# Long convolution by transforms at odd frequencies on mirrored token sums, spread between half steps of two projections

**Trace summary.** The page is one execution under the profiler, slowest core; times in us unless marked ns, Lnnn a source line. Parts: engine busy times, 40 slices in busy tenths (PEclk is TensorE's granted clock), DMA queues, the critical chain, the costliest instruction groups (busy, mean ns, idle before and its releaser), DMA issues.

```text
span 2759.5 us, 33814 instructions
## 1 busy us (share of the span) xinstructions
PE 2661.8 (96%) x13289; PEld 2184.7 (79%) x13289; DVE 1867.9 (68%) x2464; ACT 1304.6 (47%) x1682; POOL 24.9 (1%) x47
## 2 busy tenths in 40 slices
PE   4899999999999999999999999999999999999998
PEld 2499888777888888787786788888888888888886
DVE  6988857866778889888877556756554554455445
ACT  2445535445445677776532243444444434443443
POOL 1000000000000000000000000000000000000000
PEclk9899999999999999999999999999999999999999
DMA  9998765617778999999354354554555656555553
GB/s 340 401 368 297 289 237 196 214 43 264 271 262 282 315 367 367 359 372 361 136 181 186 127 187 161 192 196 149 204 181 184 198 183 196 186 193 189 192 191 120
DMA packets 179882, 643.94 MB, mean 233 GB/s; under 512 B 11099, under 2 KB 11180, under 8 KB 136856
## 3 DMA queue, kind: packets, MB, share of 16 engines
q1 hardware_dynamic: 171648, 593.53, 60.8%
q0 software_dynamic: 5248, 29.83, 2.9%
q10 hardware_dynamic: 2840, 18.56, 1.8%
HBM read 634.49 MB, written 7.39 MB: 233 GB/s over the span
## 4 chain that ended last, share of the span: by engine, by line
PE 75%; DMA 10%; DVE 9%; ACT 4%; issue 2%; ACTq 0%; SPq 0%; DVEq 0%
PE ps L2013 73%; DMA raw<-in_stream 7%; DVE w_lo L1147 4%; ACT w_hi L634 2%; DMA under_r<-in_stream 1%; DVE raw L1223 1%; DMA arena<-in_filt_w 1%; DMA arena<-in_stream 1%; PE ps L2177 0%; ACT arena L784 0%; ACT arena L655 0%; PE ps L2646 0%; DVE ps L1367 0%; DVE under_r L1241 0%; DVE arena L1935 0%
## 5 line engine op out<-in xcount | busy, mean ns | idle before, releaser
L1147 DVE TENSOR_TENSOR w_lo<-raw,w_hi 128x1024 fp32r<-128x1024 f32 x968 | 1171.8, 1223 | 678.9 <-ACT w_hi L634 671.6
L634 ACT ACTIVATE w_hi<-raw 128x1024 fp32r<-128x1024 f32 x968 | 1012.6, 1058 | 1057.7 <-PE ps L2013 970.0
L2013 PE MATMUL ps<-w_hi,r_two 128*128 128x512 f32 x2368 | 754.3, 395 | 12.4 <-DVE w_lo L1147 4.9
L2013 PE MATMUL ps<-w_hi,h_two 128*128 128x512 f32 x2432 | 755.8, 390 | 4.5 <-DVE w_lo L1147 3.0
L2013 PE MATMUL ps<-h_two,w_hi 128*128 128x256 f32 (+1 forms) x2048 | 551.5, 342 | 3.8 <-DVE w_lo L1147 3.6
L2013 PEld LDWEIGHTS ps<-w_hi,r_two 128*128 128x128 f32 x2368 | 447.2, 189 | 116.6 <-DVE w_lo L1147 17.3
L2013 PEld LDWEIGHTS ps<-w_hi,h_two 128*128 128x128 f32 x2432 | 456.6, 188 | 101.9 <-DVE w_lo L1147 4.0
L2013 PE MATMUL ps<-w_lo,h_two 128*128 128x512 f32 x1216 | 473.3, 389 | 0.0
L2013 PE MATMUL ps<-w_lo,r_two 128*128 128x512 f32 x1184 | 463.5, 392 | 0.0
L2013 PE MATMUL ps<-h_two,w_lo 128*128 128x256 f32 x1536 | 433.1, 282 | 0.0
L2013 PEld LDWEIGHTS ps<-h_two,w_hi 128*128 128x128 f32 x2048 | 354.3, 191 | 48.9 <-issue 5.9
(11 more groups left out here) (335 smaller groups left out, 1397.1 us busy)
## 6 DMA issues: line engine op xcount, KB each, us to landing
raw<-in_stream SPq DMA_DIRECT2D x516, 1024.0 KB, 5.7
under_r<-in_stream SPq DMA_DIRECT2D x58, 512.0 KB, 6.1
arena<-in_mod_units ACTq DMA_DIRECT2D x16, 1024.0 KB, 5.5
arena<-in_stream SPq DMA_DIRECT2D x25, 512.0 KB, 6.1
under_h<-in_stream SPq DMA_DIRECT2D x13, 512.0 KB, 5.6
filters<-arena POOLq DMA_DIRECT2D x4, 1280.0 KB, 10.5
arena<-filters POOLq DMA_DIRECT2D x2, 1280.0 KB, 8.0
under_r<-filters POOLq DMA_DIRECT2D x2, 1280.0 KB, 10.7
```

What stands on the lines that cost most here:

```text
L634: act.activation(dst, src, ACT.Copy).then_inc(hi_ready, 1)
L1147: dve.tensor_tensor(low, src, high, ALU.subtract).then_inc(lo_ready, 1)
L2013: return pe.matmul(o, a, b, start=start, stop=stop)
```

**Old kernel.**

- time, median of 3: 2770.56 us (2763.93 to 2773.86)
- profiled execution, span: 2759.5 us
- PE busy: 2661.8 us (96%)
- PE weight loads: 2184.7 us (79%)
- VectorE (DVE) busy: 1867.9 us (68%)
- ScalarE (ACT) busy: 1304.6 us (47%)
- GpSimd (POOL) busy: 24.9 us (1%)
- HBM traffic: 233 GB/s over the span

**Task.**

```python
def _long_conv(z, k_f, bias):
    zf = jnp.fft.rfft(z, n=2 * L, axis=1)
    y = jnp.fft.irfft(zf * k_f[None], n=2 * L, axis=1)[:, :L]
    return y + z * bias.astype(F32)

def _hyena_mixer(p, conv_w, conv_b, k_f, bias):
    pp = jnp.pad(p, ((0, 0), (1, 1), (0, 0)))
    p = pp[:, :-2] * conv_w[0] + pp[:, 1:-1] * conv_w[1] + pp[:, 2:] * conv_w[2] + conv_b
    v, x1, x2 = jnp.split(p, 3, axis=-1)
    z = v.astype(F32)
    z = x1.astype(F32) * _long_conv(z, k_f[:, 0], bias[0])
    z = x2.astype(F32) * _long_conv(z, k_f[:, 1], bias[1])
    return z.astype(p.dtype)
...
        proj = jnp.einsum('bsd,de->bse', h, w_in[l])
        p_hy, p_sgu, g_hy, g_sgu = jnp.split(proj, split_pts, axis=-1)
        y_hy = _hyena_mixer(p_hy, short_conv_w[l], short_conv_b[l], k_f, hyena_bias[l])
        y_sgu = _sgu_mixer(p_sgu, sgu_ln_g[l], sgu_ln_b[l], sgu_w_s[l], sgu_b_s[l])
        merged = (jax.nn.sigmoid(g_hy) * jnp.einsum('bsc,cd->bsd', y_hy, w_branch_hyena[l])
                  + jax.nn.sigmoid(g_sgu) * jnp.einsum('bsc,cd->bsd', y_sgu, w_branch_sgu[l]))
```

**Change tried.** Both transforms are taken at odd multiples of a base frequency in place of the even ones, and on sums and differences of token t and token 255-t. GpSimd forms these (`fold`) behind the short convolution. A forward transform is then 4 matmuls of 128x128 by 128x512, an inverse one 4. The spectral products are taken with operands of 128x1024 on VectorE, and GpSimd adds their parts and those of the gate's products. The blocks do not stand alone any more: tables give the half step of sgu_u and sgu_v ahead of which each part is issued. All turned pairs are copied by ScalarE, where VectorE copied every other one. sgu_u keeps two PSUM banks in place of four, sgu_v uses banks 0 to 3 in place of 4 to 7. The result is turned back from half step 27 on; its second half is turned by a matmul with a flipped identity. A filter's spectrum has four parts in place of five.

```diff
+LAST_TURNS = {2: 10, 4: 11}
+FORWARD_AT, INVERSE_AT = {1: 0, 5: 1, 12: 2, 16: 3}, {7: 0, 10: 1, 18: 2, 21: 3}
+FILTERED_AT = {2: (0, 0), 3: (0, 1), 6: (1, 0), 7: (1, 1), 13: (2, 0), 14: (2, 1), 17: (3, 0), 18: (3, 1)}
+GATE_AT = {8: (0, 0), 9: (0, 1), 11: (1, 0), 12: (1, 1), 19: (2, 0), 20: (2, 1), 22: (3, 0), 23: (3, 1)}
+FLIP_AT, YHY_AT = 24, 27
...
-    ang = 2 * math.pi * np.outer(n, n) / (2 * T)
-    cos, sin = np.cos(ang), -np.sin(ang)
-    alt = (-1.0) ** n
-    zs = sin.copy(); zs[:, 0] = alt
-    c0 = cos[:, :P].copy(); c0[:, 0] = alt
-    ic = cos * 2 / (2 * T); ic[0] = 1 / (2 * T)
-    inv_s = sin * 2 / (2 * T); inv_s[0] = alt / (2 * T)
+    freq = math.pi * (2 * np.r_[0:T:2, 1:T:2] + 1) / (2 * T)
+    ang = np.outer(n, freq)
     rows = lambda m: m.reshape(TH, P, -1).transpose(1, 0, 2).reshape(P, -1).astype(f)
-    dft_k = np.concatenate([rows(cos), rows(sin), rows(c0)], 1)
-    dft_z = np.concatenate([rows(cos), rows(zs), rows(ic), rows(inv_s)], 1)
+    dft_k = np.concatenate([rows(np.cos(ang)), rows(-np.sin(ang))], 1)
+    mid = np.outer(n[:P] + 0.5, freq)
+    plus, minus = np.cos(mid) + np.sin(mid), np.cos(mid) - np.sin(mid)
+    blocks = [m[:, c:c + P] for m in (plus, minus) for c in (0, P)]
+    dft_z = np.concatenate(blocks + [m.T / (2 * T) for m in blocks], 1).astype(f)
...
-        dftz = at(2560, 4, 2, T)
-        prods = at(4608, 2, 512)
-        kfs = [at(0, 5, 512), under_r[:, 1, 0:2560].rearrange("p (a n) -> p a n", a=5)]
-        yrs = [at(12288, 4, 512), under_r[:, 0, 0:2048].rearrange("p (a n) -> p a n", a=4)]
+        fold = under_r[:, 1, :].rearrange("p (s n) -> p s n", s=16)
+        dft_fwd, dft_inv, flip = at(12288, 4, P), at(13824, 4, P), at(12288, P)
+        kfs = [under_r[:, 0, b * UNIT:(b + 1) * UNIT].rearrange("p (a n) -> p a n", a=2) for b in range(2)]
+        vspec = [under_r[:, 1, q * CH:(q + 1) * CH] for q in range(2)]
+        prods = under_r[:, 1, 2 * CH:4 * CH].rearrange("p (a n) -> p a n", a=2)
+        gated4 = at(4096, 4, 512)
...
+            for n in range(24):
+                pool.wait_ge(sem("conv_out"), n + 1)
+                if n >= 16:
+                    pool.wait_ge(sem("seq_t"), (n - 16) // 2 + 1)
+                low, high = cvT[:, n, 0:P], backward(cvT[:, n, P:T], P)
+                if n < 16:
+                    pool.tensor_tensor(fold[:, n % 16, 0:P], low, high, ALU.add)
+                    pool.tensor_tensor(fold[:, n % 16, P:T], low, high, ALU.subtract).then_inc(sem("folded"), 1)
+                else:
+                    pool.tensor_copy(fold[:, n % 16, P:T], high).then_inc(sem("folded"), 1)
+                if n == 1:
+                    load("ld_dftz", (dft_fwd.rearrange("p a n -> p (a n)"), d["dft_z"][:, 0:512]),
+                         (dft_inv.rearrange("p a n -> p (a n)"), d["dft_z"][:, 512:1024]))
+                    load_filter(0)
+                    load_filter(1)
+
+            def filter_sums(b):
+
+                q = b % 2
+                cut = slice(q * 512, (q + 1) * 512)
+                pool.wait_ge(sem("product"), 4 * b + 2)
+                pool.tensor_tensor(vspec[q], vspec[q], prods[:, 1, :], ALU.add).then_inc(sem("filtered"), 1)
+                pool.wait_ge(sem("product"), 4 * b + 4)
+                pool.tensor_tensor(seq[:, 0, :, cut], seq[:, 0, :, cut], prods[:, 0, :].rearrange("p (h n) -> p h n", h=2),
+                                   ALU.subtract).then_inc(sem("filtered"), 1)
+
+            def gate_sums(b):
+
+                q = b % 2
+                cut = slice(q * 512, (q + 1) * 512)
+                pool.wait_ge(sem("gate_mul"), 2 * b + 2)
+                pairs = ((0, 3, ALU.add), (2, 1, ALU.add)) if b < 2 else ((0, 1, ALU.add), (2, 3, ALU.subtract))
+                for h, (u, v, op) in enumerate(pairs):
+                    pool.tensor_tensor(seq[:, 0, h, cut], gated4[:, u, :], gated4[:, v, :], op).then_inc(sem("gate_add"), 1)
+            filter_sums(0)
+            load_filter(2)
+            filter_sums(1)
+            load_filter(3)
+            gate_sums(0)
+            gate_sums(1)
+            filter_sums(2)
+            filter_sums(3)
+            gate_sums(2)
+            gate_sums(3)
...
-            def seq_out(n):
-
-                dve.wait_ge(sem("seq_t"), n + 1)
-                dve.tensor_copy(seq_pair(n), bank_pair(n)).then_inc(sem("seq_even"), 1)
-
             def hyena_step(g, i, k):
                 conv_step(g, i, k)
                 if i == 0 and k in (4, 6):
                     x1_row(k // 2 - 2)
-                n, rest = divmod(8 * i + k - 10, 4)
-                if rest == 0 and n % 2 == 0 and 0 <= n < 10:
-                    seq_out(n)
             phase("hyena", hyena_step, unrolled=True)
-            seq_out(10)
-
-            def filtered(b):
-
-                kf, yr = kfs[b % 2], yrs[b % 2]
-                dve.wait_ge(sem(f"ld_kf{b % 2}"), 16 * (b // 2 + 1))
-                if b >= 2:
-                    dve.wait_ge(sem("inv_mm"), 2 * (b - 1))
-                for ft in range(2):
-                    re, im = ps[:, ft, :], ps[:, 2 + ft, :]
-                    ka, kb, kc_ = kf[:, ft, :], kf[:, 2 + ft, :], kf[:, 4 if ft == 0 else 1, :]
-                    dve.wait_ge(sem("spec_mm"), 4 * b + 2 + 2 * ft)
-                    for (u, v, op, dst, part) in ((ka, kb, ALU.subtract, yr[:, ft, :], prods[:, 0, :]),
-                                                  (kb, kc_, ALU.add, yr[:, 2 + ft, :], prods[:, 1, :])):
-                        dve.tensor_tensor(dst, re, u, ALU.mult)
-                        ch(dve.tensor_tensor(part, im, v, ALU.mult))
-                        dve.tensor_tensor(dst, dst, part, op).then_inc(sem("spec_ready"), 1)
-
-            def gated(b):
+
+            def filtered(b, part):
+
+                q = b % 2
+                u, v = ps[:, 2:4, :], ps[:, 4:6, :]
+                real, imag = (kfs[q][:, a, :].rearrange("p (h n) -> p h n", h=2) for a in range(2))
+                if part == 0:
+                    dve.wait_ge(sem(f"ld_kf{q}"), 16 * (b // 2 + 1))
+                    dve.wait_ge(sem("spec_mm"), 4 * b + 2)
+                    if b >= 2:
+                        dve.wait_ge(sem("inv_mm"), 2 * b - 2)
+                    dve.tensor_tensor(vspec[q].rearrange("p (h n) -> p h n", h=2), u, imag, ALU.mult).then_inc(sem("product"), 1)
+                    dve.wait_ge(sem("spec_mm"), 4 * b + 4)
+                    if b:
+                        dve.wait_ge(sem("filtered"), 2 * b)
+                    dve.tensor_tensor(prods[:, 1, :].rearrange("p (h n) -> p h n", h=2), v, real, ALU.mult).then_inc(sem("product"), 1)
+                else:
+                    dve.tensor_tensor(seq[:, 0, :, q * 512:(q + 1) * 512], u, real, ALU.mult).then_inc(sem("product"), 1)
+                    dve.tensor_tensor(prods[:, 0, :].rearrange("p (h n) -> p h n", h=2), v, imag, ALU.mult).then_inc(sem("product"), 1)
+
+            def gated(b, part):
 
                 o, q = divmod(b, 2)
-                cut = slice(q * 512, (q + 1) * 512)
-                for lt in range(TH):
-                    dve.wait_ge(sem("inv_mm"), 2 * b + lt + 1)
-                    dve.tensor_tensor(seq[:, 0, lt, cut], ps[:, 4 + 2 * (b % 2) + lt, :], seq[:, 1 + o, lt, cut], ALU.mult)\
-                        .then_inc(sem("conv_step"), 1)
-            for b in range(4):
-                filtered(b)
-                if b:
-                    gated(b - 1)
-            gated(3)
-
-            def u_step(g, i, k):
-
-                if k % 2:
-                    done(g, k)
-                    add_halves(uT[:, 4 * i + k // 2, :], k // 2)
-                c = 8 * i + k - 3
+                if part == 0:
+                    dve.wait_ge(sem("inv_mm"), 2 * b + 2)
+                    if b:
+                        dve.wait_ge(sem("gate_add"), 2 * b)
+                by = seq[:, 1 + o, part, q * 512:(q + 1) * 512].unsqueeze(1).broadcast_to([P, 2, 512])
+                dve.tensor_tensor(gated4[:, 2 * part:2 * part + 2, :], ps[:, 6:8, :], by, ALU.mult).then_inc(sem("gate_mul"), 1)
+
+            def conv_parts(s):
+
+                if s in FILTERED_AT:
+                    filtered(*FILTERED_AT[s])
+                if s in GATE_AT:
+                    gated(*GATE_AT[s])
+                if s == FLIP_AT:
+                    last = ident[:, P - 1:P]
+                    turned = bass.AP(tensor=last.tensor, offset=last.offset, ap=[list(last.ap[0]), [-1, P]])
+                    dve.tensor_copy(flip, turned).then_inc(sem("gate_mul"), 1)
+
+            def yhy_low(s):
+
+                c = s - YHY_AT - 2
                 if 0 <= c < 8:
                     dve.wait_ge(sem("yhy_hi"), c + 1)
                     dve.tensor_tensor(r_lo[:, c, :], ps[:, 4 + c % 4, 0:T], r_hi[:, c, :].bitcast(F32), ALU.subtract)\
                         .then_inc(sem("yhy_split"), 1)
+
+            def u_step(g, i, k):
+
+                conv_parts(8 * i + k)
+                if k % 2:
+                    done(g, k)
```

(183 more changed lines are left out.)

15 lines of the change are left out of this document (5 added, 10 removed).

**After the run.** The edit saved 1.1% of the run time.

The changed kernel takes 2739.56 us (median of 4 runs, 2736.59 to 2739.77), the kernel before in the same comparison 2767.24 us (4 runs, 2762.62 to 2773.86). The ratio is 0.9892, interval 0.9874 to 0.9909: faster, clear of the noise, by 27.7 us of medians or 1.1%.

A forecast was written before the change was run, and what follows sets the result against it. TensorE was taken to set the time: 61.7 - 28 = 33.7 us off the path, about 1.2 us of last turns and 2 us of waits back, net about 30 us, giving 2740 us, range 2727 to 2757 us.

The forecast's parts named there:

- The separate block costs 61.7 us: Transforms between the hyena projection and the next: 61.7 us without weight work on TensorE, 64 matmuls being 56 us.
- the other 6 us: Rest of the separate transform block beside its matmuls: turns, VectorE products and the first tile's convolution, 6 us.
- Halving brings 28 us back on the path: Transforms: mirrored sums halve the matmuls from 64 to 32, which still cost 28 us on TensorE's path.
- spreading takes the rest off: Transforms between half steps: VectorE's products and last turns run beside projection work; with halving, 33.7 us leave the path.
- About 2 us of short waits: u and v projections: sharing two PSUM banks for u, then v on the same ones, costs an estimated 2 us.
- The last turns: End of the transforms: the two last turns come back on the path, about 1.2 us.
- GpSimd's folds and sums have time enough: Transforms: GpSimd's work, unpriced, has two to four half steps of about 2.8 us each before TensorE asks.
- the risk that they hold VectorE up: Transforms, hyena turns, weight splits: slow GpSimd sums make them wait, some 40 us, ending at 2781 us; chance of slower 0.03.
- VectorE's products fit: Transform stretch: 24 products, about 29 us, fit beside 32 weight splits, 39 us, within about 118 us.
- The spectrum left out of the opening brings nothing: Opening: dropping the fifth filter spectrum gains nothing, as the chain there runs over the stream's DMA.

**Why the prediction was right, and where its sum was not.**

The time that was forecast, 2740 us, was met within half a microsecond, with a net gain of about 30 us forecast and 27.7 us measured between medians. The main cause of the gain is the one named: 32 fp32 matmuls of 512 columns fewer on TensorE, which is the engine that sets the time. With the changed kernel's 32 issued twice, it took 2765.21 us, where the kernel before had 2766.25 us beside it: all of the gain was gone. The stretch from the end of the expert stage to the first write of the merged branches, called the stage below, was 396.4 us before and 373.7 us after the change, 22.7 us less. With the matmuls doubled it was 400.9 us, 27.2 us longer than after the change, or 0.85 us a matmul.

- **The separate block costs 61.7 us, of which 56 are matmuls.** Right: the block's span was read from the trace, and 0.88 us a matmul is close to the 0.85 that doubling measured. Among the other 6 us the prediction names the convolution of the first tile; in the trace it is that of the last tile, for which TensorE waited 1.8 us ahead of the last turns.
- **Halving brings 28 us back on the path, spreading takes the rest off.** The halving is right in its size; spreading took off about as much as it put back. The spatial product (the sgu mixer's product over the tokens, behind both projections) began 27.5 us earlier into the stage, close to the 28 us of matmuls alone. The kernel with the matmuls doubled, still spread, began it 371.1 us into the stage and the kernel before 371.4: spreading 64 matmuls gives nothing (2765 us against 2766 of before in time). With 32 matmuls in a block of their own the median gain is 8 us (2758 us; three of eight runs gained 18 to 19 us), and halved and spread it is 27.7. In that block the sums of GpSimd and the products of VectorE left TensorE idle for 14.6 us and its clock at 0.81 for 53 us. Beside half steps they lie under projection work, so the two gains can't be summed apart.
- **About 2 us of short waits from the smaller set of PSUM banks.** This term was mis-sized, 5.8 us in place of 2, and it named the wrong banks. The two banks of the u projection cost no wait. TensorE waited for the banks of the transforms, which every block now shares: 2.3 us ahead of the fourth forward transform, until VectorE's filter products had read banks 2 to 5, and twice 0.9 us ahead of an inverse transform, until a gate product had read banks 6 and 7. That is 4.1 us of idle time, and the clock of 0.86 over the 12 us around the longest wait adds 1.7 us. The last turns took 0.9 us, not 1.2. With 28 us of transforms that makes 34.7 us where 61.7 stood, 27.0 us less, and the spatial product began 27.5 us earlier into the stage.
- **GpSimd's folds and sums have time enough, with the risk that they hold VectorE up.** Mostly right. The sums of 1024 columns took 2.4 to 3.3 us, and no wait of TensorE in this stretch ended with a GpSimd instruction. The sums did slow VectorE: a weight split took 3.05 us in place of 1.23. With the sums cut to 16 columns, which leaves out most of them, all splits took 1.2 us and the wait of 2.3 us shrank to 0.45. The stage was 368.9 us, 4.8 less; 3.2 us of that lie ahead of the spatial product and 1.6 us from there on, where the clock fell for a shorter time. The risk was thus real, at 3 to 5 us of the 40 that had been put on it.
- **VectorE's products fit.** Right: its busy time is 42.62 of 62 us and 32.26 of the 48 us behind, and products reading PSUM kept 1.22 us.
- **The spectrum left out of the opening brings nothing.** Right: both traces reach the end of the expert stage at 1299.4 and 1300.4 us.
- **What was missing: the spatial product behind the change.** Its code and work are unchanged, but TensorE's clock fell earlier in it: 0.62 over 18 us where the kernel before had 0.89 over 16. This took 4.8 of the 27.5 us back, and the prediction has no term for it. With the four parts of this product set ahead of four half steps the clock stayed at 1.00 and the changed kernel took 2729.15 us; the same edit on the kernel before changed nothing that could be measured (2766.47 against 2768.13). Why the changed kernel meets the fall earlier was not settled. It was no accident of one trace: with the matmuls doubled the clock there was again 0.62 over 18 us, and a second trace of the kernel before repeated its first. The longest of the earlier waits is not the whole reason: with it nearly gone the clock there was still 0.73 over 19 us.

That the forecast came out so close is in part luck. It started from 2770.56 us, and the kernel before measured 2767.24 us beside the changed one, 3.3 us less; the terms add up to a gain of 30.5 us, 2.8 us more than the medians show, and the two errors nearly cancel. In the traced stage the gain is 22.7 us: the sum was too high by the missing 4.8 us and by the waits, and the medians differ by 6 us more than the traces do. The two traces of the kernel before (spans 2759.5 and 2757.3 us) are shorter than most of its runs, whose median is 2766 to 2768 us. Across traces the end of the expert stage, ahead of all that was changed, lies anywhere from 1297.2 to 1305.3 us. What makes most runs of the kernel before longer than its traces was not found, so 5 of the 27.7 us lie outside the stage and have no cause shown.

**What to carry to other kernels.**

When TensorE bounds a kernel, halving a block's matmuls may only be worth its full time if the vector work between them is put beside other matmuls; alone, the block became a chain of waits here (8 us of 27 by the median). Price the two together and not as a sum. Ask of each bank that the spread work shares who reads it last, and where that reader stands in its engine's order. After such a change look at the next stages too, as a stage of small fp32 matmuls that had kept its clock may lose it.

**What the runs showed of the hardware.**

- VectorE and GpSimd hold each other up where VectorE reads two inputs from SBUF. A weight split of 128x1024 took 3.05 us beside a GpSimd sum and 1.23 us alone; products with one input in PSUM kept 1.21 us beside such sums, and GpSimd's sum or difference of 128x128 took 0.45 us alone and 1.38 us where it began during a weight split. The Trainium skill, "SBUF — State Buffer", section "Who interferes with whom", states that a VectorE instruction with two SBUF inputs contends with a GpSimd instruction that reads SBUF, that their shared ports are an exclusive lock, and that issue order decides who blocks. The trace agrees: the split of 3.05 us (1543.07 to 1546.12) began second and ended 1.07 us after the sum (1542.64 to 1545.05), so nearly all of its 1.21 us came behind it.
- TensorE's clock can fall while its rows show no gap. In the spatial product it was busy for 18.00 of 18.00 us, and still four 128x128 fp32 matmuls (eight records) went from 1.16 to 2.08 us, at the lower of the two levels (1.2 and 2.4 GHz). Before the fall it had run nothing but such small fp32 matmuls since the spatial product began. With projection half steps between them the clock stayed at 1.00.
- A wait of 2.3 us among the half steps came with a mean clock of 0.86 over the 12 us around and behind it; with that wait at 0.45 us the same stretch had 1.00. The fall does not follow from a wait each time: ahead of the transforms of the kernel before, TensorE waited 1.8 and 0.7 us in both of its traces, and the clock of the 10 us around these waits (1480 to 1490 us) was 1.00 in one and 0.83 in the other.
